# An encoder block on eight cores: two small loads ahead of the second token tile, the sines behind the eighth weight split

### What is the reference?

```python
h = rms_norm(x, g_mix);  z = h @ w_in
qa, ka, va, cq, ckv, krope, gates = split(z)
y_a = sliding_window_attention(qa, ka, va)        # 8 heads, 2 kv heads, ALiBi, sinks
q  = rms_norm(cq, g_cq) @ w_uq                    # 8 heads x (64 + 32 rotary)
kv = rms_norm(ckv, g_ckv) @ w_ukv                 # compressed keys and values
k  = concat(kv[..., :64], broadcast(krope))       # rotary key shared by the heads
y_b = chunk_causal_attention(rope(rms_norm(q)), rope(rms_norm(k)), kv[..., 64:])
m  = sigmoid(gA) * (y_a @ w_branch_a) + sigmoid(gB) * (y_b @ w_branch_b)
x  = x + m @ w_out
x  = x + square(relu(rms_norm(x) @ w_ff1)) @ w_ff2
```

### Which lines change?

Three edits. The two small loads are issued ahead of the transposed token tile 1. ScalarE's two sines stand behind the splits of units 6 and 7, no longer ahead of them. And the squares of z wait for the product themselves, as the read of z ahead of them does.

```diff
             first_load(0)
             first_load(1)
+            small_loads()
             x_load(1)
-            small_loads()
             x_load(2)
...
             def z_squares(n):
                 z = PS[:, z_bank(n), 0:CR]
+                act.wait_ge(z_done, n + 1)
                 if n:
                     act.wait_ge(z_ss_ready, 2 * n)
...
             split_hi(4)
             split_hi(5)
-            sines()
             split_hi(6)
             split_hi(7)
+            sines()
             wkv_high()
             x_square(0)
             split_hi(8)
```

### What does the profiler show before the change?

How to read it: one execution, slowest core, us unless ns; L and a number is a source line. 1 busy time by engine, 2 the same in 40 slices (tenths; PEclk the granted TensorE clock), 3 DMA queues, 4 the chain that set the end, 5 groups by cost and what they waited for, 6 DMA issues and landing times.

```text
span 262.3 us, 3761 instructions; the slowest of 8 cores (258.4 to 262.3 us)
## 1 busy us (share of the span) xinstructions
PE 248.7 (95%) x1300; PEld 206.2 (79%) x1300; DVE 213.4 (81%) x286; ACT 199.5 (76%) x291; POOL 73.1 (28%) x116
## 2 busy tenths in 40 slices
PE   7899599999999999999999989999999999999995
PEld 6778378887798887579999768788788888888883
DVE  1466368996899699898785999996999898998982
ACT  3284659799798968677758567799999999778760
POOL 0299864899888663000000000000000000000000
PEclk9999779999999999999999999999999999999999
DMA  6999996899949967299133599999999999999302
GB/s 165 292 335 335 323 325 250 257 283 307 314 153 298 339 216 252 66 292 322 44 82 126 183 269 271 334 311 367 335 345 319 339 325 331 339 317 331 129 1 80
DMA packets 19491, 67.56 MB, mean 258 GB/s; under 512 B 2440, under 2 KB 2954, under 8 KB 19342
## 3 DMA queue, kind: packets, MB, share of 16 engines
q1 hardware_dynamic: 19312, 67.32, 80.0%
q10 hardware_dynamic: 160, 0.00, 0.0%
HBM read 66.78 MB, written 0.52 MB: 257 GB/s over the span
## 4 chain that ended last, share of the span: by engine, by line
PE 56%; POOL 20%; DVE 10%; issue 5%; ACT 4%; DMA 3%; SPq 1%; DVEq 0%; POOLq 0%; ACTq 0%
PE PS L1046 39%; PE PS L1055 6%; PE PS L1246 5%; PE PS L1230 4%; POOL k_scale L578 4%; DMA pos_i<-in_pos_cols 3%; ACT w_hi L698 3%; DVE w_lo L1413 2%; POOL ang L599 2%; POOL ang L600 2%; DVE w_lo L1411 2%; POOL c_to_x L647 1%; POOL k_ms L656 1%; POOL cx_scale L578 1%; POOL cx_ms L640 1%
## 5 line engine op out<-in xcount | busy, mean ns | idle before, releaser
L1413 DVE SCALAR_TENSOR_TENSOR w_lo<-raw,w_first,w_hi 128x1024 fp32r<-128x1024 f32 (+1 forms) x57 | 71.0, 1279 | 11.8 <-ACT w_hi L698 11.6
L698 ACT ACTIVATE w_hi<-raw,w_first 128x1024 fp32r<-128x1024 f32 (+2 forms) x58 | 64.0, 1127 | 6.1 <-PE PS L1046 2.3
L1411 DVE TENSOR_TENSOR w_lo<-raw,w_hi 128x1024 fp32r<-128x1024 f32 x48 | 57.5, 1221 | 4.8 <-ACT w_hi L698 2.3
L698 ACT ACTIVATE w_hi<-raw 128x1024 fp32r<-128x1024 f32 x48 | 50.0, 1058 | 10.1 <-PE PS L1046 10.1
L1075 PE MATMUL PS<-w_first,xT 128*128 128x160 f32 x128 | 20.6, 316 | 1.7 <-DMA xT<-in_x_first 1.2
L1046 PE MATMUL PS<-w_hi,hT_hi 128*128 128x512 f32 (+1 forms) x56 | 18.8, 430 | 3.2 <-ACT w_hi L698 3.1
L1075 PEld LDWEIGHTS PS<-w_first,xT 128*128 128x128 f32 x128 | 19.0, 202 | 2.6 <-DVE w_first L1427 1.8
L1046 PE MATMUL PS<-w_lo,x2T_hi 128*128 128x512 f32 x64 | 20.0, 393 | 0.4 <-DVE w_lo L1413 0.4
L1046 PE MATMUL PS<-w_hi,x2T_hi 128*128 128x512 f32 x64 | 20.2, 397 | 0.0
L1046 PE MATMUL PS<-w_hi,uT_hi 128*128 128x512 f32 x64 | 19.8, 390 | 0.0
L1046 PE MATMUL PS<-w_hi,x2T_lo 128*128 128x512 f32 x64 | 19.8, 390 | 0.0
(11 more groups left out here) (244 smaller groups left out, 504.4 us busy)
## 6 DMA issues: line engine op xcount, KB each, us to landing
raw<-in_w SPq DMA_DIRECT2D x64, 512.0 KB, 8.2
raw<-in_wg SPq DMA_DIRECT2D x16, 512.0 KB, 11.6
raw<-in_wq SPq DMA_DIRECT2D x8, 512.0 KB, 12.6
x_nat<-in_x_tokens SPq DMA_DIRECT2D x8, 512.0 KB, 9.9
raw<-in_wo SPq DMA_DIRECT2D x8, 512.0 KB, 8.8
xT<-in_x_all SPq DMA_DIRECT2D x7, 512.0 KB, 12.3
raw<-in_wa SPq DMA_DIRECT2D x4, 512.0 KB, 10.8
raw<-in_wb SPq DMA_DIRECT2D x4, 512.0 KB, 4.4
```

Source lines behind the costliest of these rows:

```text
L698: act.activation(w_hi[u % HI_RING][:, start:w], raw[s][:, start:w], ACT.Copy, scale=1.0 if g is None else g).then_inc(hi_done, 1)
L1411: dve.tensor_tensor(w_lo[s][:, 0:w], raw[s][:, 0:w], hi, ALU.subtract).then_inc(unit_ready, 1)
L1413: dve.scalar_tensor_tensor(out=w_lo[s][:, 0:w], in0=raw[s][:, 0:w], scalar=g, in1=hi, op0=ALU.mult, op1=ALU.subtract).then_inc(unit_ready, 1)
```

### What were the times without the change?

| | us |
|---|---|
| median of 3 runs | 266.97 (265.94 to 267.19) |
| the profiled execution | 264.12 |
| span of its slowest core (core 3) | 262.3 |
| spans of the eight cores | 258.4 to 262.3 |
| TensorE busy, of the span | 248.7 (95%) |
| VectorE busy | 213.4 (81%) |
| ScalarE busy | 199.5 (76%) |
| GpSimd busy | 73.1 (28%) |

### What was predicted before the run?

The prediction took a rigid 213.1 us chain behind unit 13's split on the slowest core as the bound. With unit 13 landing at 47.1, the span falls 262.3 to 260.2, 2.1 saved from 266.97: 264.9 us, range 262.6 to 266.3.

### What happened to the run time?

The edit saved 0.62% of the run time.

The changed kernel takes 264.95 us (median of 13 runs) beside 266.82 for the kernel before on the same chip: ratio 0.9938 with a 95% interval of 0.9921 to 0.9955, so 1.2 to 2.1 us faster. On a second chip the ratio was 0.9963 (0.9947 to 0.9979), about 1.0 us of 264.48.

The account below looks back on a forecast made before the run.

Parts of the forecast that it names:

- Positions near 9.1: Start of GpSimd's angles: positions, issued ahead of the second token tile, land near 9.1 instead of 11.11, 2.1 us earlier.
- Sine at 27.4 to 28.75: ScalarE's first sine, now behind units 6 and 7, starts between the end of unit 7's split and today's time.
- TensorE's idle time goes, unit 7 done near 30.7: TensorE ahead of unit 6: 3.13 us of idling vanish; units 6 and 7 take 3.4 at full clock, not 6.8.
- c_q at 32 to 33: ScalarE's read of c_q comes at 32.4 instead of 37.21, 4.8 us earlier.
- First key scale at 37.7 to 38.9: GpSimd's first key scale, 5.29 us behind c_q; GpSimd's slack is used up and may cost up to 1.2.
- Unit 13 asked for 6.7 to 6.9 behind it: ScalarE wants unit 13's high half that long after the first key scale, at 44.5 to 45.7.
- The landing decides, at 45.4 to 47.1: Unit 13's load lands at 45.4 on core 3, 47.1 on core 7, no earlier than before; core 7 becomes slowest.
- lands later still: Rival: unit 13 lands from 48.0 on, gain below 1.3 us, 265.9 us and up, no change; chance 0.13.
- 213.1 from unit 13 to the end, a rigid chain: From unit 13's high half to the span's end takes a fixed 213.1 us, so only when unit 13 is split matters.
- The sum of 2.1: Slowest core's span falls from 262.3 to 260.2 us, 2.1 saved, carried over to the median of 266.97.
- The clock falls in the new gap: Rival: TensorE's 2.1 us gap after unit 7 lowers the clock, 3.3 us lost, 266.2 us; chance 0.10.
- Stays low: Rival: clock stays low from c_q's transposes to unit 13, 2.3 to 3.5 us lost, 269.9 us; chance 0.05.

Follow-up runs that it names:

- sines alone: Kernel before with only the sines moved behind units 6 and 7 (with the wait in the squares of z), small loads unmoved: ratio 0.9997 to the kernel before.
- both holds lifted: Changed kernel with two loads cut to an eighth, VectorE waiting for the first key's mean square, halo transfers behind tile 3's z squares: ratio 0.9916 to before.

### Why was the prediction right, and where it was not?

- *Time.* 264.9 forecast, 264.95 measured. On the second chip the gain was half of it, 1.0.
- *Positions near 9.1:* 8.79 to 9.53 on the eight cores. Right, and the whole gain. The second token tile cost nothing further on, as taken: it landed at 10.37 to 11.51 (9.45 to 10.86 before) and TensorE waits 0.40 to 1.68 us for it on seven cores (0.20 to 0.99 on five before), but ScalarE still waits for the landing of unit 4 on all eight, 0.33 to 2.04.
- *Sine at 27.4 to 28.75:* 26.75 to 28.88. *TensorE's idle time goes, unit 7 done near 30.7:* 30.4 to 31.6. *c_q at 32 to 33:* 30.95 to 33.15, on core 2 held by the landing of the rows of tile 0 (1.75 us), which the working did not price. All three right in size, the sine and c_q up to 0.7 and 1.0 us early on some cores. The two about TensorE were worth nothing by themselves: sines alone had no idle time there and c_q at 32.94 to 34.27, and no gain.
- *First key scale at 37.7 to 38.9:* 37.31 to 39.20. The size is right, for the clause that GpSimd's slack is used up. The distance of 5.29 that stood under it did not hold: 5.3 to 7.3 in the changed kernel.
- *Unit 13 asked for 6.7 to 6.9 behind it.* This step failed. On core 6 it was 47.48 - 38.55 = 8.9, since GpSimd's steps were stretched beside VectorE's low halves. The working let the two engines stretch each other in the angles and not in the scales.
- *The landing decides, at 45.4 to 47.1.* Right on three of the eight cores: 0, 2 and 7 split unit 13 0.02 us behind its landing, at 45.68, 48.18 and 46.03; the 48.18 is 1.1 beyond the later landing read, which is the rival "lands later still". On the other five the load had landed 0.3 to 3.3 us before, and ScalarE still had the halo's transfers to issue, which wait for GpSimd's scale of tile 1. The prediction's own sign of being wrong, a slowest core whose unit 13 was long there, came on core 6: landed at 44.22, split at 47.48. Its reading of core 7 before was such a case too: landed at 47.1, split at 47.58, 0.10 behind the halo.
- *213.1 from unit 13 to the end, a rigid chain.* The step that failed in kind. It repeated in before because GpSimd's scale of tile 1 led to both unit 13 and the scales of tile 2, so that unit 13 was 2.3 to 2.4 us ahead of these on all cores; with both holds lifted it is 4.4 to 5.6 ahead, and the end follows the scales. In the traced execution it was also longer, 214.6 on core 2, with the lower clock behind 180 us.
- *The sum of 2.1.* In the traces the slowest core gained 1.05 up to the scores and the median core 1.5; the timed 1.87 agrees with the forecast better than its terms deserve, so the close hit is in part luck.
- *The rivals.* "The clock falls in the new gap": on core 2 it stayed at 1.00 behind 2.19 us; on core 3, behind 1.9, it was 0.67 from 35 to 40. Of the Trainium skill's rule ("TensorE: Matmul & The Clock Gate", Part 1), that an idle stretch brings the lower level back, core 3 agrees and core 2, with the longer gap, does not; so the length of the gap alone does not decide it here. "Stays low" did not come: from 40 to 50 core 2 shows 1.00.

### What carries over to other kernels?

When the same distance repeats between one event and the end, look for the event behind both: here a weight split and a GpSimd step both followed from an earlier GpSimd step, and only lifting the holds on the split showed that the other carried the end. Where a row puts a wait down to a landing, compare the landing (issue and time to land) with the end of the wait: on core 7 before it had come 0.5 us earlier. Price a stall on the busy engine by what is next in line, and run each half of a change alone: the half that removed TensorE's visible 3.13 us was worth nothing, and the half that let an engine at 28% busy start 2 us earlier was worth all of it. An engine that is rarely busy over the span can be most of the chain of one stage.

### What did the runs show of the hardware?

GpSimd's mean square of the key sums (128x8) takes 0.28 us alone, 1.16 to 1.36 where one low half on VectorE (1.28 us) had started ahead of it, and 2.27 to 2.28 where two ran back to back, ending 0.06 to 0.15 us behind them in the rows compared; held apart by a wait it took 0.28 on all eight cores. I had taken the two engines to slow each other a little, not to stop one another. The Trainium skill, "SBUF — State Buffer", section "SBUF: two separate sides", says that a VectorE instruction with two inputs in SBUF and a GpSimd instruction that reads there exclude one another, whichever starts first, for the whole instruction; the low half reads two such inputs (`raw` and `w_hi`). Where the low half starts first the rows agree, those of k_scale too: 2.50 to 2.75 us behind a low half that had just started, 1.65 otherwise. Where GpSimd starts first they do not: on core 3 of the kernel before, a low half ran from 43.91 to 45.19, in its usual 1.28 us, inside the k_scale of 43.74 to 45.39. That it is this port no run shows.

The granted clock of 0.88 to 0.91 at 180 to 200 us, on all eight cores of the first trace of the changed kernel, was 1.00 in the second, of the same kernel on another chip.
